# First mixing row made block by block with evictions on ScalarE, zero filling in nine pieces, and the rotation's swap inside the next product

### What does this kernel compute?

```python
hm = x * (1 + sc) + sh
# rwkv7_time_mix(hm, ...)
h_prev = jnp.concatenate([shift0[:, None, :].astype(h.dtype), h[:, :-1]], axis=1)
xx = h_prev - h
xr, xw, xk, xv, xa, xg = [h + xx * mu[i] for i in range(6)]
r = xr @ w_rkv[0]
k = xk @ w_rkv[1]
v = xv @ w_rkv[2]
...
q = (hm @ p['w_q'][j]).reshape(B, T, N_GROUPS_B, Q_HEADS, HEAD_DIM)
q = partial_rotary(q, pos).reshape(B, T, N_GROUPS_B, KV_HEADS, REP, HEAD_DIM)
```

### What was edited?

- `x` is loaded into the second half of the mixing buffer, so that the first half can be written while x is still being transposed.
- The eviction of the sixteen halves moves from VectorE to ScalarE; the sample rows are transposed after the first two halves.
- VectorE makes difference and first mixing row block by block, and the first TensorE group waits for its inputs one by one.
- The copy of x is issued at the second projection store. The zeros go in nine pieces of at most six blocks, one before every second store.
- The swap of a product is issued in the middle of the next product and no longer after it.

```diff
-        self.x = self.mix[:].rearrange("p a k n -> p (a k n)")[:, 0:TILES * D].rearrange("p (t n) -> p t n", t=TILES)
+        self.x = self.mix[:, 1].rearrange("p k n -> p (k n)")[:, 0:TILES * D].rearrange("p (t n) -> p t n", t=TILES)
...
+    FILL = 6
...
@@ gpsimd
-                pool.dma_start(T["x_in"][0][0:NP, :], T["x_prompt"]).then_inc(s_cp, 16)
-                pool.dma_start(T["x_in"][0][NP:NT, :], T["x_sample"]).then_inc(s_cp, 16)
                 pool.wait_ge(s_zz, 1)
-                pool.dma_start(T["x_in"][0][NT:, :], z[0:9 * P - NT, :]).then_inc(s_cp, 16)
                 slots = T["xs_d"].rearrange("(b p) n -> p b n", p=P)
-                pool.dma_start(slots, z[:].rearrange("p (o n) -> p o n", o=1).broadcast_to([P, NBLK + 2, D])).then_inc(s_cp, 16)
                 over = T["ysl_d"][(NE // 2 + 1) * P:, :].rearrange("(b p) n -> p b n", p=P)
-                pool.dma_start(over, z[:].rearrange("p (o n) -> p o n", o=1).broadcast_to([P, over.shape[1], D])).then_inc(s_cp, 16)
+                zeroed = [v[:, b:b + FILL] for v in (slots, over) for b in range(0, v.shape[1], FILL)]
                 for n, (g, m, o) in enumerate(outputs()):
+                    if n == 1:
+                        pool.dma_start(T["x_in"][0][0:NP, :], T["x_prompt"]).then_inc(s_cp, 16)
+                        pool.dma_start(T["x_in"][0][NP:NT, :], T["x_sample"]).then_inc(s_cp, 16)
+                        pool.dma_start(T["x_in"][0][NT:, :], z[0:9 * P - NT, :]).then_inc(s_cp, 16)
+                    if n % 2 and 1 <= n // 2 <= len(zeroed):
+                        piece = zeroed[n // 2 - 1]
+                        pool.dma_start(piece, z[:].rearrange("p (o n) -> p o n", o=1).broadcast_to([P, piece.shape[1], D])).then_inc(s_cp, 16)
...
@@ vector
-                for u in range(2 * KC):
-                    k, half = divmod(u, 2)
-                    dve.wait_ge(s_xt, u + 1)
-                    dve.tensor_scalar(hT[:, k, 1 + half * 512:1 + half * 512 + 512], ps[u % 2][:, 0, :],
-                                      mod[:, 1, k, NS:NC], mod[:, 0, k, NS:NC], ALU.mult, ALU.add).then_inc(s_h, 1)
-
-                dve.wait_ge(s_xt, 2 * KC + 1)
+                dve.wait_ge(s_xst, 1)
...
-                dve.wait_ge(s_h, 2 * KC)
+                def mixed(m, row, k):
+                    dve.scalar_tensor_tensor(out=mix[:, m % 2, k, :], in0=xx[:, k, :], scalar=mu[:, row, k:k + 1],
+                                             in1=hT[:, k, 1:1 + NT], op0=ALU.mult, op1=ALU.add).then_inc(s_mx, 1)
+
                 for k in range(KC):
+                    dve.wait_ge(s_h, 2 * k + 2)
                     dve.tensor_tensor(xx[:, k, 0:NP], hT[:, k, 0:NP], hT[:, k, 1:1 + NP], ALU.subtract).then_inc(s_xx, 1)
+                    dve.wait_ge(s_xx, k + 2)
+                    mixed(0, 0, k)
...
@@ tensor
+                x_transposes(0)
+                x_transposes(1)
                 pe.wait_ge(s_m, 1)
                 for k in range(KC):
                     pe.transpose(pm[:, 0, k * NS:(k + 1) * NS], xs[:, k * P:(k + 1) * P], ident[0:NS, 0:NS])
                     ins = pe.transpose(pm[:, 1, k * NS:(k + 1) * NS], sh0[:, k * P:(k + 1) * P], ident[0:NS, 0:NS])
-                ins.then_inc(s_xt, 1)
+                ins.then_inc(s_xst, 1)
+                for u in range(2, 2 * KC):
+                    x_transposes(u)
                 pe.wait_ge(s_h, 2 * KC)
...
                     for i, (lhsT, rhs) in enumerate(parts):
+                        if mixed is not None:
+                            pe.wait_ge(s_mx, mixed + i + 1)
...
@@ scalar
+                act.wait_ge(s_m, 1)
+                for u in range(2 * KC):
+                    k, half = divmod(u, 2)
+                    act.wait_ge(s_xt, u + 1)
+                    act.activation(hT[:, k, 1 + half * 512:1 + half * 512 + 512], ps[u % 2][:, 0, :], ACT.Identity,
+                                   scale=mod[:, 1, k, NS:NC], bias=mod[:, 0, k, NS:NC]).then_inc(s_h, 1)
...
@@ projections, tensor
                     for k in range(KC):
+                        if k == KC // 2 and 1 <= n <= NR:
+                            swap(n - 1)
                         for s, (lo, hi) in enumerate(zip(SPLIT, SPLIT[1:])):
...
                     product(n)
-                    if 1 <= n <= NR:
-                        if n >= 2:
-                            pe.wait_ge(s_e, n - 1)
-                        swap(n - 1)
```

More of the change, by code:

```diff
@@ L298, in phase_mix @@
         s_xt = A.sem("x_transposed")
+        s_xst = A.sem("sample_rows_transposed")
         s_h = A.sem("h_half_ready")
@@ L367, in _ @@
                     pool.dma_start(T["proj_d"][m, o * P:(o + 1) * P, :], ev[:, n % 2]).then_inc(s_evf[n % 2], 16)
-                pool.wait_ge(s_cp, 80)
+                pool.wait_ge(s_cp, 16 * (3 + len(zeroed)))
                 pool.wait_ge(s_st, 32)
@@ L393, in _ @@
                                   ALU.subtract).then_inc(s_xx, 1)
-                dve.wait_ge(s_h, 2 * KC)
+                def mixed(m, row, k):
+                    dve.scalar_tensor_tensor(out=mix[:, m % 2, k, :], in0=xx[:, k, :], scalar=mu[:, row, k:k + 1],
+                                             in1=hT[:, k, 1:1 + NT], op0=ALU.mult, op1=ALU.add).then_inc(s_mx, 1)
                 for k in range(KC):
+                    dve.wait_ge(s_h, 2 * k + 2)
                     dve.tensor_tensor(xx[:, k, 0:NP], hT[:, k, 0:NP], hT[:, k, 1:1 + NP], ALU.subtract).then_inc(s_xx, 1)
+                    dve.wait_ge(s_xx, k + 2)
+                    mixed(0, 0, k)
                 link(dve.tensor_tensor(xs[:], xs[:], ada[0:NS, D:2 * D], ALU.mult))
                 dve.tensor_tensor(xs[:], xs[:], ada[0:NS, 0:D], ALU.add).then_inc(s_sh, 1)
-                dve.wait_ge(s_xx, KC + 1)
-                for m, row in enumerate((0, 2, 3, 1, 4, 5)):
+                dve.wait_ge(s_xt, 2 * KC)
+                for m, row in tuple(enumerate((0, 2, 3, 1, 4, 5)))[1:]:
                     if m >= 2:
@@ L405, in _ @@
                     for k in range(KC):
-                        dve.scalar_tensor_tensor(out=mix[:, m % 2, k, :], in0=xx[:, k, :], scalar=mu[:, row, k:k + 1],
-                                                 in1=hT[:, k, 1:1 + NT], op0=ALU.mult, op1=ALU.add).then_inc(s_mx, 1)
+                        mixed(m, row, k)
             @block.tensor
@@ L418, in _, with x_transposes @@
                 pe.wait_ge(s_x, 16)
-                for u in range(2 * KC):
+                def x_transposes(u):
                     k, half = divmod(u, 2)
@@ L429, in _, with group @@
                     ins = pe.transpose(pm[:, 1, k * NS:(k + 1) * NS], sh0[:, k * P:(k + 1) * P], ident[0:NS, 0:NS])
-                ins.then_inc(s_xt, 1)
+                ins.then_inc(s_xst, 1)
+                for u in range(2, 2 * KC):
+                    x_transposes(u)
                 pe.wait_ge(s_h, 2 * KC)
-                def group(g, parts, rows=P):
+                def group(g, parts, rows=P, mixed=None):
                     pe.wait_ge(s_e, g + 1)
                     for i, (lhsT, rhs) in enumerate(parts):
+                        if mixed is not None:
+                            pe.wait_ge(s_mx, mixed + i + 1)
                         for s in range(3):
@@ L443, in _ @@
                 for m in range(3):
-                    pe.wait_ge(s_mx, KC * (m + 1))
+                    if m:
+                        pe.wait_ge(s_mx, KC * (m + 1))
                     for o in range(KC):
@@ L447, in _ @@
                         pe.wait_ge(s_wr[n % 4], 16 * (n // 4 + 1))
-                        group(n, [(wr[:, n % 4, k, :], mix[:, m % 2, k, :]) for k in range(KC)])
+                        group(n, [(wr[:, n % 4, k, :], mix[:, m % 2, k, :]) for k in range(KC)], mixed=None if n else 0)
                 for n, (g0, _, _, wid, _, m) in enumerate(LORA):
```

### What did one profiled run look like?

One profiled execution on the slowest core, in us unless ns is written; L12 is line 12 of the kernel. 1 busy time (PEld: TensorE's weight loads), 2 busy tenths in 40 slices (PEclk: granted clock), 3 DMA queues, 4 the chain that ended last, 5 costly groups with the idle time before them and its releaser, 6 DMA issues. The chain is left out here.

```text
span 4083.2 us, 71369 instructions
## 1 busy us (share of the span) xinstructions
PE 3346.0 (82%) x27000; PEld 1940.9 (48%) x27001; DVE 1597.8 (39%) x3182; ACT 1005.0 (25%) x1584; POOL 639.7 (16%) x495
## 2 busy tenths in 40 slices
PE   5499997799897593899996598996995874999874
PEld 1166653688887352333332245664885441333321
DVE  0210010576677585222221732001675764222226
ACT  0000011332321220344332100012663211343322
POOL 0000000332323022000000100000680321000001
PEclk9799988799998696999998698998997986999997
DMA  9962213111211636799996631224764536999995
GB/s 396 379 271 73 82 63 122 65 40 48 69 40 42 223 119 252 275 358 400 397 399 235 248 88 52 74 76 93 187 163 142 166 140 251 381 399 398 394 358 211
DMA packets 366385, 833.86 MB, mean 204 GB/s; under 512 B 35502, under 2 KB 123840, under 8 KB 360409
## 3 DMA queue, kind: packets, MB, share of 16 engines
q1 hardware_dynamic: 276876, 485.28, 34.9%
q0 software_dynamic: 61856, 244.44, 15.3%
q10 hardware_dynamic: 27408, 100.66, 6.4%
HBM read 667.97 MB, written 166.56 MB: 204 GB/s over the span
## 5 line engine op out<-in xcount | busy, mean ns | idle before, releaser
L2070 PE MATMUL moe_ps_h<-experts_w_in,moe_xT 128*64 x1472 | 660.8, 606 | 72.4 <-DVE moe_lane L2214 35.8
L2073 PE MATMUL moe_ps_h<-moe_lane,moe_xT 128*64 128x512 f32 x1472 | 660.9, 607 | 0.0
L2070 PEld LDWEIGHTS moe_ps_h<-experts_w_in,moe_xT 128*64 128x64 f32 x1472 | 200.5, 140 | 489.7 <-issue 489.7
L2666 PE MATMUL qkv_ps<-qkv_hh,projections_wr 128*128 128x352 f32 (+1 forms) x1152 | 347.6, 466 | 22.1 <-DVE qkv_qsT L2617 19.6
L2070 PE MATMUL moe_ps_y<-experts_w_out,moe_hT 128*64 x768 | 343.1, 600 | 18.8 <-ACT moe_lane L2148 18.8
L438 PE MATMUL mix_ps<-first_mix,first_wr 128*128 128x344 f32 x1152 | 336.2, 455 | 22.0 <-issue 22.0
L2073 PE MATMUL moe_ps_y<-moe_lane,moe_hT 128*64 128x512 f32 x768 | 343.1, 600 | 0.0
L2148 ACT ACTIVATE moe_lane<-experts_w_in 128x1024 f32 x190 | 200.0, 1055 | 568.7 <-SPq L1985 225.4
L2214 DVE COPY moe_lane<-experts_w_in 128x1024 f32 x190 | 130.1, 695 | 453.7 <-SPq L1985 197.0
L2666 PEld LDWEIGHTS qkv_ps<-qkv_hh,projections_wr 128*128 128x128 f32 x1152 | 225.5, 196 | 141.4 <-DVE qkv_qsT L2617 20.1
L438 PEld LDWEIGHTS mix_ps<-first_mix,first_wr 128*128 128x128 f32 x1152 | 220.7, 192 | 137.0 <-issue 24.3
(11 more groups left out here) (414 smaller groups left out, 5451.7 us busy)
## 6 DMA issues: line engine op xcount, KB each, us to landing
experts_w_in<-in_moe_w_in_dram SPq DMA_DIRECT2D x116, 2048.0 KB, 22.5
experts_w_out<-in_moe_w_out_dram POOLq DMA_DIRECT2D x58, 2048.0 KB, 13.9
ada_w<-in_ada_w_dram SPq DMA_DIRECT2D x32, 1536.0 KB, 21.7
moe_X<-t_xs_d ACTq DMA_DIRECT2D x52, 512.0 KB
t_proj_d<-mix_ev POOLq DMA_DIRECT2D x48, 516.0 KB
experts_w_in<-in_moe_w_in_dram ACTq DMA_DIRECT2D x6, 4096.0 KB, 13.6
t_ysl_d<-moe_y ACTq DMA_DIRECT2D x48, 512.0 KB, 7.5
wkv_raw<-t_proj_d SPq DMA_DIRECT2D x40, 516.0 KB
```

The lines of the kernel that those rows point to most:

```text
L2070: ins = pe.matmul(out[column(0), half], lhsT[:, k, column(0)], rhs, start=start and i == 0, stop=stop and i == 1)
L2073: ins = pe.matmul(out[column(1), half], lhsT[:, k, column(1)], lane[:, q % LANE, i], start=start and i == 0, stop=stop and i == 1)
L2666: ins = pe.matmul(ps[n % 2][:, s, 0:hi - lo], wr[:, n % 4, k, :], hh[:, 0, k, lo:hi], start=(k == 0), stop=(k == KC - 1))
```

### How fast was the old version?

| | |
|---|---|
| median of 3 runs | 4088.0 us |
| profiled execution, its own time | 4084.98 us |
| its span | 4083.2 us |
| TensorE matmul busy | 3346.0 us (82%) |
| VectorE busy | 1597.8 us (39%) |
| ScalarE busy | 1005.0 us (25%) |
| mean DMA rate | 204 GB/s over the span |

### Faster or slower?

The edit saved 1.3% of the run time.

The kernel after the change takes 4031.71 us (median of 4 runs, 4026.56 to 4034.16); the kernel before, measured beside it, takes 4082.49 us (median of 4, 4076.36 to 4092.36). The ratio is 0.9873, with a 95% interval of 0.9859 to 0.9888: 51 us, or 1.3%, faster. The profiled execution took 4034.16 us with a span of 4032.4 us.

A forecast was written before the change was run, and what follows sets the result against it. It took VectorE's chain before group 0 and TensorE's waits for the rotation in the projections as the bounds; 25 and 28 us sum to 53, less a little for a slow starting clock: 4037 us, range 4018 to 4058.

The forecast's parts named there:

- Mixing: 25 us forecast: Start of the mixing stage: group 0 ends at 204 us instead of 229, 25 us earlier, carried to the stage's end.
- end its transposes near 188 us: Mixing, before group 0: TensorE finishes transposing x near 188 us.
- the group was put at 14 to 17 us: Mixing: TensorE needs 14 to 17 us for group 0, ending at 204 us.
- VectorE's shorter chain: Mixing: without evictions, VectorE makes differences and mixes from about 178.5 us, 20 us with waits, done near 199.
- Projections: 28 us forecast: Rotated products: swapping in the middle of the next product removes waits and lower clock, 28 us less.
- half a product (7 us) covers VectorE's 3.4 us: Projections: after a mid-product swap, the remaining 7 us of matmuls cover the 3.4 us chain.
- The stretch of seven products: Projections: seven products at 14.0 us and six swaps at 2.2 make 111 us, against 139 before.
- I count nothing for it: Zero filling, 27 MB in nine pieces beside the mixing groups: 7 to 8 us per piece, no gain or loss counted.
- The feared way to a slower time: Nine zero pieces each delay eviction and TensorE 8 us: 72 us back, 4107 us; chance 0.02 of over 0.5% slower.

### Why was the prediction right?

The main cause of the 51 us: TensorE, which has no gap in the matmuls that follow in either stage, lost two kinds of time there, waiting and running at a lower clock behind each wait, and the change takes both away. About 23 us come from the start of the mixing (the first group starts 20.2 us earlier and takes 2.8 us less) and 32 us from the six rotated products (19.6 us of waits, 12 us of lower clock); some 4 us went the other way in stages that the change doesn't touch (the recurrence between the two took 519.1 us from first to last state product before and 522.5 after, and between 519.4 and 526.0 in the other kernels tried).

- The forecast was 4037 us in a range of 4018 to 4058; measured were 4031.7 us. It named both places, with 25 us for the first and 28 us for the second.
- **Mixing: 25 us forecast, 23.0 measured, with two terms off against each other.** The forecast had TensorE end its transposes near 188 us and group 0 end at 204. ScalarE needed 0.76 us for a half, about VectorE's 0.78, and TensorE's sixteen small transposes of sample rows stood in between for 1.8 us, so the last eviction ended at 192.0, where it had ended at 190.1 before the change. On the other hand the group was put at 14 to 17 us and took 14.2 at clock 1.00, because TensorE came straight from the transposes. With TensorE held until the whole first row was written, 8.7 us, the group took 16.9 us and ended 10.4 us later.
- **What part of the mixing's change does it.** The forecast put the gain in VectorE's shorter chain, which it placed right (199 us forecast, 200.0 measured). But after the change that chain is not what ends last: the group starts on the last eviction. With the evictions back on VectorE, each pair ahead of its block's difference and mix, the last eviction ended at 210.0 us and the group at 226.9, only 2.4 us before the old 229.3. In that order of work handing the evictions to ScalarE is thus worth 20.6 of the 23 us, since it both empties VectorE's queue and lets TensorE reach its first group early and with its clock up. This overlaps with the 10.4 us of the wait input by input and does not add to them: without either part the 23 us don't come in full. VectorE doing all evictions first and the blocks after them, with TensorE waiting input by input, was not tried; an estimate from the rows is that 14 to 16 of the 23 us would come that way too.
- **Projections: 28 us forecast, 31.6 measured.** The mechanism was right: half a product (7 us) covers VectorE's 3.4 us. The stretch of seven products was forecast at 111 us and took 110.6. That it fits so closely is in part luck: a swap took 1.9 us where 2.2 were counted, and the first product took 15.7 us at clock 0.90 where 14.0 were counted. Too short was the stretch itself: the product behind the last wait was also slow before (17.2 us at clock 0.82) and now takes 13.9; those 3.3 us lay outside the stretch that was summed. With the swap moved alone, the kernel took 4048.1 us, 34 us less than the kernel before on the same chip (ratio 0.9916, 0.9889 to 0.9942), and the products' busy time fell from 347.6 to 334.9 us beside the 19.5 us of waits.
- **The filling: "I count nothing for it" was right as a price and incomplete as an account.** Spaced out alone, in the kernel before, it brought nothing (4082.8 us, ratio 1.0016 to the kernel before). But left at the start under the rest of the change, it made TensorE stop for 17.9 us and the kernel take 4045.4 us (ratio 0.9922, where the whole change has 0.9873). Before, the zeros ended just in time: the third eviction came 4.0 us late, because its buffer was still held by the first store (ScalarE was idle for 16.9 us instead of the usual 12.9), yet TensorE had a group of slack and did not wait. With the groups 23 us earlier the eviction is 31 us late and the slack is used up. Moving the filling is therefore no gain of its own but the condition under which some 20 of the other 23 us arrive.
- The feared way to a slower time, nine pieces each holding up a store and TensorE, did not come: no eviction waited for a store (the view of ScalarE's waits has only TensorE in it), since a store's buffer has 28 us and a piece takes about 8.

### What carries over to other kernels?

When an engine is made ready earlier, look at what used to be finished just in time, and above all at big transfers ahead of small ones in the same queue; a wait that cost nothing because of one group of slack becomes real when the slack moves. Price a short wait of TensorE with the slower matmuls that may follow it: six waits of 3.3 us cost 20 us themselves and 12 us more in clock, while six of 1.0 to 1.6 us cost 8.5 us and no clock. And when several engines share a chain, ask which of them the next stage really starts on: here it was the last eviction, not the last mix.

### What did the runs show of the hardware?

The clock fell after each of six waits of 2.9 to 3.5 us between the rotated products: the next product took 15.5 to 17.2 us instead of 13.9. With the swap placed so late that TensorE waits six times for 1.0 to 1.6 us, it did not fall. In the slowest of these products (2498.87 to 2515.85 us before the change, clock 0.82 on average) the granted clock is 0.50 at first and 1.00 afterwards:

```profile
2499.00:2504.00 5.00, 5.00 (x9) 3.07 (x10) 1.23 (x1) 1.00 (x2) 0.53 (x1) 0.50 0.26 105
2506.00:2515.00 9.00, 9.00 (x32) 5.90 (x31) 0.00 (x0) 0.00 (x0) 0.00 (x0) 1.00 0.01 2
```

The Trainium skill, "TensorE: Matmul & The Clock Gate", Part 1, says that the clock gate has two states, 1.2 and 2.4 GHz, and none between. The trace agrees: the 0.82 to 0.90 of these products are means over a part at 0.50 and a part at 1.00.

A wait need not have the same effect twice. TensorE waits 2.56 us ahead of the first rotated product in every kernel of this document. In four of the eight traces that product then took 14.1 to 14.2 us at clock 1.00, in the other four 15.7 to 15.9 us at 0.89 or 0.90. The first line is the kernel before, the second the kernel after:

```profile
2424.72:2438.90 14.18, 14.18 (x49) 9.44 (x50) 0.55 (x5) 0.00 (x0) 0.00 (x0) 1.00 0.75 158
2403.50:2419.16 15.66, 15.66 (x49) 10.21 (x50) 0.54 (x5) 0.00 (x0) 0.00 (x0) 0.90 0.68 143
```

Another case lies in the low-rank products of the mixing, where TensorE waits 1.16 us at 540 us. After the change the clock was at 0.50 from 543 us to beyond 566 us, although TensorE was busy without a gap until 566.4; the same 48 matmuls took 25.4 to 26.1 us in seven of the eight traces. In the kernel with the late swap, whose mixing stage is identical, the clock stayed at 1.00 until 553 us and they took 17.9 us. Stretches of the kernel after, then of the kernel with the late swap:

```profile
540.00:560.00 20.00, 19.35 (x38) 11.49 (x39) 9.25 (x8) 6.18 (x7) 2.66 (x5) 0.57 0.33 132
```

```profile
540.00:560.00 20.00, 17.00 (x48) 9.70 (x48) 9.16 (x8) 8.71 (x9) 3.90 (x8) 0.84 0.48 187
```

The last store of the mixing was issued at 673.4 us in the first and at 663.9 us in the second, though both ended group 0 at the same time (206.2 to 206.3). By the first rotated product the kernel with the late swap was 14.9 us ahead (2388.6 against 2403.5 us): 9.5 us of it had come by the end of the mixing, where the two kernels are the same, and 5.4 us between the two stages. That lead is why this run was not slower as a whole, and it lies within the spread between runs of one kernel (16 us for the four of the kernel before). Why the clock fell in one execution and not in the other, and whether the wait is what lowers it in the low-rank products, was not tried.
